# A two-layer decoder trunk: first squares ahead of the SSM preparation, stages re-ordered, squares of later norms added in pairs on GpSimd

**Profiler page.** The page is one execution under the profiler, slowest core; times in us unless marked ns, Lnnn a source line. Parts: engine busy times, 40 slices in busy tenths (PEclk is TensorE's granted clock), DMA queues, the critical chain, the costliest instruction groups (busy, mean ns, idle before and its releaser), DMA issues.

```text
span 2051.9 us, 29007 instructions; the slowest of 8 cores (2044.4 to 2051.9 us)
## 1 busy us (share of the span) xinstructions
PE 1946.4 (95%) x10372; PEld 893.2 (44%) x10544; DVE 988.8 (48%) x1437; ACT 630.2 (31%) x1040; POOL 84.9 (4%) x166
## 2 busy tenths in 40 slices
PE   4699999999999999999999979999999999999996
PEld 1245444444444444444444434444444444444443
DVE  6779664444545444422444876444446223233235
ACT  6424762222332103121332258222224110101123
POOL 1001000000000000000000000000000000000000
PEclk9899999999999999999999989999999999999998
DMA  9638741221441133242384864212242220413104
GB/s 234 138 70 158 142 99 21 42 42 21 143 73 31 31 52 74 52 83 33 102 196 92 166 145 82 73 21 42 42 144 42 42 42 7 66 31 52 31 11 164
DMA packets 80171, 160.52 MB, mean 78 GB/s; under 512 B 17696, under 2 KB 50848, under 8 KB 77216
## 3 DMA queue, kind: packets, MB, share of 16 engines
q0 software_dynamic: 22352, 80.19, 23.5%
q1 hardware_dynamic: 55120, 77.41, 12.7%
q10 hardware_dynamic: 2560, 1.05, 0.3%
HBM read 195.68 MB, written 27.39 MB: 109 GB/s over the span
## 4 chain that ended last, share of the span: by engine, by line
PE 89%; ACT 3%; DVE 2%; issue 2%; SPq 2%; DMA 1%; ACTq 1%; DVEq 0%
PE ps L911 85%; PE ps L1068 2%; SPq L697 1%; PE ps L1048 1%; DMA km<-k_mid 1%; ACTq L1297 1%; DVE tmp L1433 1%; ACT sq L1268 1%; DVE tmp L1657 0%; PE ps L1015 0%; PE ps L1019 0%; DMA ud<-stg 0%; PE ps L995 0%; SPq L710 0%; SPq L739 0%
## 5 line engine op out<-in xcount | busy, mean ns | idle before, releaser
L911 PE MATMUL ps<-h,slot 128*128 128x512 bf16 x5255 | 1194.0, 380 | 18.5 <-DVE h L1436 6.9
L911 PEld LDWEIGHTS ps<-h,slot 128*128 128x128 bf16 x5376 | 525.8, 98 | 649.3 <-issue 23.8
L1433 DVE TENSOR_TENSOR actb<-ps,sgf 128x512 bf16<-128x512 f32 x176 | 121.5, 691 | 416.6 <-PE ps L911 396.6
L911 PE MATMUL ps<-actb,slot 128*128 128x512 bf16 x1379 | 304.2, 379 | 1.5
L1415 ACT ACTIVATE sgf<-ps 128x512 f32<-128x512 f32 x176 | 105.0, 597 | 630.3 <-PE ps L911 623.8
L1436 DVE SCALAR_TENSOR_TENSOR acc<-gt,ps 128x512 f32<-128x512 f32 x180 | 123.4, 687 | 238.2 <-PE ps L911 236.4
L1408 ACT ACTIVATE gt<-ps,hb 128x512 f32<-128x512 f32 x192 | 131.0, 687 | 332.8 <-PE ps L911 332.7
L911 PEld LDWEIGHTS ps<-actb,slot 128*128 128x128 bf16 x1408 | 137.8, 98 | 166.1
L1433 DVE TENSOR_TENSOR x<-ps,x 128x512 f32<-128x512 f32 x192 | 130.2, 689 | 134.1 <-PE ps L911 134.1
L854 POOL DMA_DIRECT2D slot<-wts x144 | 76.0, 530 | 1757.8 <-PE ps L911 1589.8
L1268 ACT ACTIVATE sq<-x 128x512 bf16<-128x512 f32 x160 | 94.5, 624 | 116.1 <-DVE x L1436 60.4
(11 more groups left out here) (137 smaller groups left out, 1004.9 us busy)
## 6 DMA issues: line engine op xcount, KB each, us to landing
slot<-wts POOLq DMA_DIRECT2D x150, 512.0 KB, 6.2
x<-xT SPq DMA_DIRECT2D x16, 512.0 KB, 17.1
x<-xT SPq DMA_DIRECT2D x4, 2048.0 KB, 16.4
x_mid<-x SPq DMA_DIRECT2D x4, 2048.0 KB, 8.5
x<-x_mid SPq DMA_DIRECT2D x4, 2048.0 KB, 17.2
outT<-x SPq DMA_DIRECT2D x4, 2048.0 KB, 6.7
uc<-stg SPq DMA_DIRECT2D x64, 64.0 KB, 6.3
hc<-stg SPq DMA_DIRECT2D x32, 128.0 KB, 2.8
```

The lines of the kernel that those rows point to most:

```text
L911: ins = e.matmul(out, lhsT=a, rhs=b, start=k == 0, stop=k == len(pairs) - 1)
L1433: return e.tensor_tensor(out=out, in0=a, in1=b, op=op)
```

**Old kernel.**

- time, median of 3 runs: 2053.72 us (2052.08 to 2054.45)
- the profiled execution's own time: 2053.78 us
- its span, slowest core (core 4): 2051.9 us (cores 2044.4 to 2051.9)
- TensorE matmul busy: 1946.4 us, 95%
- VectorE busy: 988.8 us, 48%
- ScalarE busy: 630.2 us, 31%
- GpSimd busy: 84.9 us, 4%
- mean granted TensorE clock of the cores: 0.985 to 0.987 of full

**Task.**

```python
for l in range(2):
    h = rms_norm(x, norm1[l])
    z = h @ w_in[l]                          # 512 SSM, 1024 conv, 512 pool, 3*1024 gates
    y_a = s5_mixer(u_a, ...) @ ssm_w_proj    # 32 groups, 64 complex states each
    y_b = conv_module(v_b, ...)              # GLU, causal depthwise conv (31 taps), layer norm, silu, proj
    y_c = pool_mixer(u_c, ...)               # causal means over 2, 4, 8, 16 tokens
    x = x + (g0 * y_a + g1 * y_b + g2 * y_c) @ w_out
    h = rms_norm(x, norm2[l])
    x = x + (silu(h @ w_gate) * (h @ w_up)) @ w_down
return rms_norm(x, final_norm)

def rms_norm(x, g):
    return x * rsqrt(mean(x * x, -1) + 1e-6) * g
```

**Modification.** The squares of norm 0 are put right after the first two steps of the SSM preparation instead of after eight and the first turns; tiles 5 to 7 of its first block are squared on VectorE. The first projection waits for each applied tile rather than for the whole block. The order of `finish`, `u` blocks and preparation steps in layer 0 is new, and a part of the last `u` block's layout DMAs goes from SyncE's queue to ScalarE's. Weight slots 0 and 1 of the first six wait for earlier or other pieces of x. `KM` gets a place in SBUF of its own at that time and is loaded earlier. Convolution block 2 is put before the end of the scan, block 3 takes the place it had. For norms 1 to 4, except the last block of norm 4, GpSimd adds the odd tile of squares to the even one and `stat` takes four matmuls.

```diff
@@ course, layer 0
-            step(g0, 6)
-            step(ra)
             squares(0)
-            step(g0, 2)
             finish(0)
             squares(1)
-            step(g0, 2)
             finish(1)
-            drain(block("u", l, 0))
             squares(2)
-            step(g0, 2)
+            ub = block("u", l, 0)
+            step(ub, 2)
+            finish(2)
+            step(ub, 2)
+            squares(3)
+            step(g0, 3)
             ub = block("u", l, 1)
             step(ub, 2)
-            finish(2)
...
+            finish(3)
+            step(g0, 5)
+            step(ub, 2)
+            put("pt_in", l)
...
@@ course, both layers
         for whats in conv(l, 1):
             for what in whats:
                 put(*what)
             step(sc, 2)
+        for whats in conv(l, 2):
+            for what in whats:
+                put(*what)
+            step(sc, 2)
         drain(sc)
...
-        drain(conv(l, 2))
+        drain(conv(l, 3))
@@
-    KM = at("km", [8, 4, 128], BF16, o_rc + 9216)
-    WPR = at("wpr", [4, 1024], BF16, o_x + 32768)
+    KM = at("km", [8, 4, 128], BF16, o_rb + 8192)
+    WPR = at("wpr", [4, 1024], BF16, o_rb + 8192)
@@
+    def paired(n, b):
+
+        return n > 0 and (n, b) != (4, 3)
+
@@ sync
-                for h in range(l, 2):
+                for h in range(l or b == 3, 2):
...
         def km_in(l):
             t = ds("km")
-            e.wait_ge(P.sem, P.at("st1", l, 3))
+            e.wait_ge(V.sem, V.at("apply", 2 * l, 3))
+            e.wait_ge(P.sem, P.at("in_mats", l, 3, 1))
@@ gpsimd
+        def square(n, b, kt):
+            if paired(n, b) and kt % 2:
+                e.wait_ge(A.sem, A.at("square", n, b, kt))
+                e.tensor_tensor(out=SQ[:, kt - 1], in0=SQ[:, kt - 1], in1=SQ[:, kt], op=ALU.add
+                                ).then_inc(G.sem, G.tick("pair", n, b))
@@ tensor, stat
-            e.wait_ge(A.sem, A.at("square", n, b, 7))
-            chain(ps[:, i], [(ONESB[:, :], SQ[:, kt]) for kt in range(KT)]).then_inc(P.sem, P.tick("stat", n, b))
+            if (n, b) == (0, 0):
+                e.wait_ge(V.sem, V.at("square", n, b))
+                e.wait_ge(A.sem, A.at("square", n, b, 4))
+            else:
+                e.wait_ge(A.sem, A.at("square", n, b, 7))
+            if paired(n, b):
+                e.wait_ge(G.sem, G.at("pair", n, b))
+            chain(ps[:, i], [(ONESB[:, :], SQ[:, kt]) for kt in range(0, KT, 2 if paired(n, b) else 1)]).then_inc(P.sem, P.tick("stat", n, b))
```

More of the change, by code:

```diff
@@ L96, in course, with prep @@
     made = [0, 0]
-    def prep(l, ra):
+    def prep(l):
         yield [("z_dt", l)]
         yield [("z_mag", l)]
[L101 to L105, removed]
+        yield [("z_nine", l)]
+        yield [("z_sin", l)]
+        yield [("z_cos", l), ("z_pow", l)]
+        yield [("z_den", l)]
         for what in ("z_f", "z_bre", "z_bim", "z_fbt"):
@@ L182, in ssm @@
                     put("st1", l, pt + 1)
-                    if pt == 2:
-                        put("km_in", l)
                     state["sums"] = pt + 2
@@ L199, in course @@
     put("begin")
-    ra = turns(0, 0, 4)
-    g0 = prep(0, ra)
+    g0, ra = prep(0), turns(0, 0, 4)
     step(g0)
@@ L204, in course @@
     put("k_zero")
+    step(g0)
     for l in range(NL):
@@ L214, in finish @@
                 put("apply", 0, b)
-            step(g0, 6)
-            step(ra)
             squares(0)
-            step(g0, 2)
             finish(0)
             squares(1)
-            step(g0, 2)
             finish(1)
-            drain(block("u", l, 0))
             squares(2)
-            step(g0, 2)
+            ub = block("u", l, 0)
[4 more added lines that the diff above has]
+            step(g0, 3)
             ub = block("u", l, 1)
             step(ub, 2)
-            finish(2)
-            drain(ub)
-            squares(3)
-            step(g0, 2)
+            finish(3)
+            step(g0, 5)
+            step(ub, 2)
+            put("pt_in", l)
             ub = block("u", l, 2)
             step(ub, 2)
[L234 to L238, removed]
-            step(g0, 2)
+            step(g0, 2)
+            step(ra, 3)
+            step(ub, 2)
+            step(g0, 3)
+            ub = block("u", l, 3)
+            step(ub, 2)
+            step(ra, 2)
+            step(g0, 2)
+            step(ub, 2)
             drain(ra)
             want_tabs(l)
[L242 to L246, removed]
             step(g0, 2)
@@ L265, in course @@
                 want_tabs(l)
-                if k == 6:
+                if k == 3:
                     drain(g0)
@@ L272, in course @@
                     hc.clear()
+                if k == 9:
+                    put("km_in", l)
             for whats in blocks("p", l, (2, 3)):
@@ L344, in course @@
         put("glu", l, 1)
-        drain(conv(l, 3))
         put("ln_sum", l, 3)
@@ L396, in course @@
                 if l + 1 < NL:
-                    gen = prep(l + 1, iter(()))
+                    gen = prep(l + 1)
                 for f in range(2):
@@ L517, in build_once @@
     ACTB = at("actb", [NB, 8, 512], BF16, o_ra)
-    CV = [at("cv%d" % i, [4, 512], F32, o) for i, o in enumerate((o_rb, o_rb + 8192, o_x, o_x + 8192))]
+    CV = [at("cv%d" % i, [4, 512], F32, o) for i, o in enumerate((o_rb, o_x + 32768, o_rc + 9216, o_x))]
     WC = at("wc", [16, 2, 9, 16], BF16, o_rc)
@@ L542, in build_once @@
     ACC = [at("acc%d" % i, [3, 512], F32, o_x + 8192 * i) for i in range(2)]
-    GT = [at("gt%d" % i, [512], F32, o_rb + 2048 * i) for i in range(8)]
-    ACCE = [at("acce%d" % i, [3, 512], F32, o_rc + 8192 * i) for i in range(2)]
+    GT = [at("gt%d" % i, [512], F32, (o_x + 24576 if i > 3 else o_rb) + 2048 * i) for i in range(8)]
+    ACCE = [at("acce", [3, 512], F32, o_rc), ACC[1]]
     STG = [at("stg%d" % i, [4, 512], BF16, o_x + o) for i, o in enumerate((0, 4096, 32768, 36864, 8192, 12288, 40960))]
@@ L641, in u_landed @@
     def u_landed(e, l, b):
-        for name in "uv"[:1 + l]:
+        for name in "uv"[:1 + (l or b == 3)]:
             e.wait_ge(ds("%s%d_%d" % (name, l, b)).sem, ds("%s%d_%d" % (name, l, b)).at())
@@ L839, in x_first @@
                 t = ds("slot%d" % n)
-                if n % 2 == 0:
-                    b = (0, 1, 3)[n // 2]
-                    e.wait_ge(ds("x%d_3" % b).sem, ds("x%d_3" % b).at(0))
+                x = {0: "x0_1", 1: "x0_3", 2: "x1_3", 4: "x3_3"}.get(n)
+                if x:
+                    e.wait_ge(ds(x).sem, ds(x).at(0))
                 e.dma_start(out=slot(n)[:, :], in_=d_w[LOADS[n][0], LOADS[n][1]]).then_inc(t.sem, t.tick(n))
@@ L879, in hc_pad @@
             e.memset(HC[:, :, :, 0:4], 0.0).then_inc(G.sem, G.tick("hc_pad", l))
-        parts = dict(begin=begin, k_zero=k_zero, x_first=x_first, load=load, pt_in=pt_in, uc_pad=uc_pad, hc_pad=hc_pad)
+        parts = dict(begin=begin, k_zero=k_zero, x_first=x_first, square=square, load=load, pt_in=pt_in, uc_pad=uc_pad, hc_pad=hc_pad)
         for what, *at in order:
@@ L930, in proj @@
                 e.wait_ge(*slot_in(n))
-            if h_of is not None:
+            if h_of and h_of > 0:
                 e.wait_ge(V.sem, V.at("apply", h_of, b))
             w = slot(n)
-            chain(ps[:, i], [(w[:, (m * 8 + kt) * 128:(m * 8 + kt + 1) * 128], H[:, b, kt]) for kt in range(KT)]
-                  ).then_inc(P.sem, P.tick(*key))
+            for kt in range(KT):
+                if h_of == 0:
+                    e.wait_ge(V.sem, V.at("apply", 0, b, kt))
+                t = e.matmul(ps[:, i], lhsT=w[:, (m * 8 + kt) * 128:(m * 8 + kt + 1) * 128], rhs=H[:, b, kt], start=kt == 0,
+                             stop=kt == KT - 1)
+            t.then_inc(P.sem, P.tick(*key))
         def u(l, b, m):
@@ L1259, in square @@
         def square(n, b, kt):
+            if (n, b) == (0, 0) and kt > 4:
+                return
             if kt == 0:
@@ L1290, in u_rows @@
         def u_rows(l, b):
-            if l == 0:
+            if l == 0 and b < 3:
                 return
@@ L1344, in conv @@
                     e.wait_ge(ds("k_out").sem, ds("k_out").at(l))
-                for pt in (2 * b - 4, 2 * b - 3):
-                    if b > 1:
+                if b == 1:
+                    e.wait_ge(ds("stg2").sem, ds("stg2").at("c", l, 2))
+                    e.wait_ge(ds("stg3").sem, ds("stg3").at("p", l, 3))
+                for pt in range(2):
+                    if b == 3:
                         e.wait_ge(ds("g_out%d" % pt).sem, ds("g_out%d" % pt).at(l))
@@ L1581, in inside, with square @@
                ).then_inc(V.sem, V.tick("k0", l, h))
+        def square(n, b, kt):
+            if (n, b) == (0, 0) and kt > 4:
+                if kt < 7:
+                    e.wait_ge(*x_sem(n, b, kt))
+                tt(SQ[:, kt], X[:, b, kt], X[:, b, kt], ALU.mult).then_inc(V.sem, V.tick("square", n, b))
         def apply(n, b):
@@ L1588, in apply @@
```

(6 more changed lines are left out.)

**Outcome.** The edit cost 1.0% of the run time.

| | before | changed |
|---|---|---|
| time, median | 2054.06 us (4 runs) | 2073.07 us (4 runs) |
| ratio, 95% interval | | 1.0100 (1.0071 to 1.0129) |
| profiled execution: time, span | 2053.78, 2051.9 us | 2080.81, 2079.2 us |

The changed kernel is slower by about 20 us; 2011 us was forecast. The comparisons leave out runs in which one die was disturbed, so from here on experiments are given by their ratio to the kernel before.

The account below looks back on a forecast made before the run. The prediction took TensorE to bound the kernel nearly everywhere; 13 us of work, 20 us of idle time and 9.5 us for KM summed to 42.5 us saved, giving 2011 us, 80% between 1997 and 2031.

Parts of the forecast that it names:

- 13 us less TensorE work: Sums of squares in fifteen blocks of the later norms: sixty fewer matmuls, 13.6 us, of which 13 come off the end.
- 20 us less idle time at the start: First 108 us: TensorE idles 51 us, mostly waiting for first squares, layout of u and applied tiles; 20 us saved.
- 9.5 us from KM: TensorE's single 9.5 us wait for KM goes wholly, since its load no longer waits for the first SSM stage.
- a little: After the first 108 us, VectorE is busy 105.7 of 122 us, so some gain may be lost in the scan.
- The early squares: Start of layer 0: squares starting when x lands begin u blocks much earlier; the squares wait was counted as 31.1 us.
- a floor: First 108 us: VectorE's 68.82 us and the transfers of x, DMA share 0.77, limit the idle time saved.
- The rest of the start: Tile-by-tile waits hide most of the apply (6.9 us wait); a second queue shortens the layout wait (12.8 us).
- for no net change: End of the scan: convolution block 2, now put there, should fill TensorE's hole, with no net change in time.
- The strongest way to the other side: Later norms: late last pair, 3.5 us wait in each of fifteen blocks, 52 us lost, about 2063 us; slower 0.04.

**Why the prediction was wrong.**

The forecast was 2011 us, from 13 us less TensorE work, 20 us less idle time at the start and 9.5 us from KM. The kernel took 2073 us. The failed step is the second, the 20 us: that squares which start when x lands, and not behind the SSM preparation, would begin the projections much earlier. They began 2.4 us earlier, and the preparation, which now comes behind the norm, was given no cost beyond "a little" that might be lost in the scan. It cost about 16 to 22 us.

**Main cause: the SSM preparation of layer 0 was moved behind the norm, and VectorE finishes it too late.** Putting only the old order of the start back into the changed kernel took it from 1.010 to 0.996 of the time before, 27 us, or 22 us counting only dies whose cores all had a granted clock of 0.98 or more; adding only the new start to the kernel before cost 15.6 us. The order was put back as a whole, so that it is the preparation in it rests on the trace. Each engine takes its work in program order, so in the changed kernel VectorE waits for x and for the norm's scales in time that it used to fill with preparation. An intermediate of that preparation (`bbar`) ended near 66 us instead of 21, the short convolution kernel (`ks`) near 133 instead of 115. From there SyncE's 32 issues for its write-out (20.5 us) ran 14 us later, the copies into HC stood behind them, VectorE waited 7.6 us for the first copy, and the first convolution block began 13.0 us later than before. Moving the write-out behind the first two copies gave 10 us back (6 us at a clock of 0.98 or more) and ended VectorE's wait, so this queue was on the path. But the first convolution block, at 200.6 us on core 0, started no earlier, since ScalarE then waited 11.0 us for a later copy into HC; how much of the 13.0 us the queue makes is not shown.

**The early squares.** The first sum of squares came 5 us earlier (16.05 instead of 21.25 us), but the second waits for x and came only 2.7 us earlier, and the first u projection stands behind both. It gained 2.4 us. With the preparation in its old order, the first block's squares ahead of it or behind most of it made no measurable difference (0.9963 and 0.9958). I had read the 21.3 us wait for the squares as the squares' own place in the queue; much of it was x on its way. (Of the 31.1 us that I counted for the squares in the first 108 us, 29.4 lie there.) I did name VectorE and the transfers of x as a floor, and then gave the floor no time: TensorE's idle time in the first 108 us fell by 3.9 us, not by 20, and rose by 11.3 us in the next 122.

**The rest of the start.** Right: with the new start's order put back, but the waits tile by tile and the second layout queue kept, the first SSM stage started 9.3 us earlier than before the change (96.4 instead of 105.7 us). The wait for the layout fell from 12.8 to 7.0 us, that for applied tiles from 6.9 to 2.3. This part of the 20 us was there to be had, and the late preparation hid it.

**Convolution block 2, "for no net change".** In layer 0 it cost time. The buffer of block 1 now lies where two staging tiles are, so ScalarE waited 10.1 us for a pool layout DMA out of one of them, and TensorE 4.0 us for ScalarE. Between the first convolution block and the merge the changed kernel lost another 7.8 us on core 4 (13.0 to 20.8). With the start alone added to the kernel before, only 0.9 us were lost there; with the pairs taken out of the changed kernel, 10.0 (202.0 to 296.3 us, before 186.3 to 270.6); with the old order of the start put back, 12.7, of them 8.6 in one wait of TensorE for ScalarE's buffer. So this loss belongs neither to the start nor to the pairs; that it is the buffer alone, and not also KM's earlier load, was not tried by itself.

**KM.** Right: the 9.5 us wait is gone, and layer 1, where convolution block 2 also comes earlier, won 12.2 us between its first SSM stage and its merge.

**The pairs.** Right in direction, wrong in size: alone on the kernel before they brought 5.1 us (3.1 to 7.2) and not 13. The add of the last pair takes 1.15 us or more after the last square, and TensorE waited for it six times, 6.5 us in all, where I had counted next to nothing. They brought about 5 us in the changed kernel too: on die 1, whose clock was the same, the median core took 2063.8 to 2069.1 us without them and 2060.4 to 2062.2 with them. The strongest way to the other side that I named, 3.5 us of wait in each of fifteen blocks, did not happen either: it took its 3.62 us of other work from norm 0, and in norm 1 13.98 us of other matmuls stand between two sums.

**What stays open.** On core 4, which kept its clock, the change costs 7.6 us: 20.8 in layer 0, less what KM and the pairs give back. The slowest core costs the rest: in all four timed runs the cores of die 0 had a mean granted clock of about 0.97. In the profiled one, core 0 stood at 0.81 through most of 172 to 330 us, and its merge began at 307.0 instead of 291.4 us. Two of its stretches (stretch, its us, busy us and instructions of TensorE, weight loads, VectorE, ScalarE and GpSimd, then clock, DMA share, GB/s):

```profile
140.00:160.00 20.00, 18.57 (x97) 8.62 (x96) 11.90 (x12) 4.57 (x9) 0.00 (x0) 1.00 0.25 34
200.00:220.00 20.00, 19.91 (x218) 8.67 (x220) 19.31 (x22) 6.77 (x12) 2.12 (x4) 0.81 0.77 137
```

Around a wait the rows look different: on core 4 the clock was at or near the lower of its two levels (1.2 of 2.4 GHz), 0.50 to 0.54, from 65 to 74 us, around the end of a 10.5 us wait of TensorE for the SSM matrices, and full again from 76 us. Core 0 stood at 0.81 with TensorE busy. The start alone, with similar waits, had a mean clock of 0.984 and 0.986 on the two dies, and the changed kernel with the write-out moved was as low on two cores of the other die in its profiled execution (0.974), so why die 0 fell in every run of the changed kernel was not isolated.

Counting only dies whose cores all had a clock of 0.98 or more, the terms nearly add up. The median core took about 2048 us before, 2061 changed, 2064 with the start alone and 2042 with the pairs alone. So the start costs about 16 us, the pairs bring 5 to 6, and about 2 us of cost are left for KM and convolution block 2 together, which were not tried apart.

**What to carry to other kernels.**

A wait at the head of a program is worth only what its release starts: before moving work out of a wait's way, list for each in-order engine what it did during the wait, and where that work goes. Here 45 us of lateness in a small VectorE step cost more than the early squares brought, and part of it reached TensorE through a queue of 32 small DMA issues, so a chain is followed through the issuing queues as well. A cheaper sum on TensorE is worth its matmuls less the time by which its input now comes later.

**What the runs showed of the hardware.**

**VectorE's apply is slower beside GpSimd's adds.** With the pairs alone added to the kernel before, the mean of a 128x512 `h<-x,cols_s,rs` rose from 746 to 806 ns. Within that run, the eight tiles of one apply in norm 1 took 6.28 us where the kernel before took 5.39, with one GpSimd add in the same time; the operation that reads PSUM beside x kept its 0.69 us, also inside an add. VectorE's timeline, pairs alone:

```profile
537.06 0.69 DVE L1448 SCALAR_TENSOR_TENSOR x<-ps,x 128x512 f32<-128x512 f32 x1 [1.04 <-PE ps L921]
542.50 6.28 DVE L1448 SCALAR_TENSOR_TENSOR h<-x,cols_s,rs 128x512 bf16<-128x512 f32 x8 [3.02 <-ACT rs L1292]
```

and GpSimd's:

```profile
536.88 1.16 POOL L858 TENSOR_TENSOR sq<-sq 128x512 bf16<-128x512 bf16 x1 [2.30 <-ACT sq L1280]
543.56 1.36 POOL L858 TENSOR_TENSOR sq<-sq 128x512 bf16<-128x512 bf16 x1 [5.52 <-ACT sq L1280]
```

The add inside the apply took 1.36 us, the one outside it 1.16. The Trainium skill's page "SBUF — State Buffer", section "SBUF: two separate sides", says that a VectorE operation with two SBUF inputs and a GpSimd operation that reads SBUF lock a shared port pair against each other for a whole instruction; by that rule, the trace agrees: 0.89 us for one add, and nothing on the operation with a PSUM input.

**The price of a GpSimd add.** The sixty adds took 1.19 us in the mean. The Trainium skill's page "GPSIMD Engine Reference", section "Elementwise — side-by-side cycle accounting", gives about 2.6 cycles per element for an add of two tensors, measured with fp32 and 2048 elements; at the 1.2 GHz that the page gives for GpSimd, 512 elements take 1.11 us, an estimate. The trace agrees nearly: the adds here are bf16, and the shortest took 1.15 us.

**An issue on SyncE's queue took 0.60 us, 32 of them 20.5 us.** The Trainium skill's page "DMA: Bandwidth & Descriptors", section "Issuing engines are not separate DMA queues", calls the time to initiate a DMA usually small relative to the DMA itself. Here it was not small in sum: each of these DMAs landed about 2 us after its issue (medians of 1.8 to 2.7 us by size), but the 32 issues held the queue for 20.5 us, and the queue was on the chain.
